# A transformer layer on eight cores: C projected in plain f32, gates moved beside V, softmax divided after the values

## The diff under test

C becomes eight units of 128 output channels with the raw f32 weights stationary and a plain f32 copy of the 78-token window (`xcwin`) moving, so nothing of its weights is split and nothing is turned. VectorE multiplies the result by the reciprocal root into the convolution's input. The gate tiles ga 1, gs 0 and gs 1 move into the V stage, which takes four tiles ahead of each V unit; two more ring slots (`rawy`) open there, and the copy of the own columns (`xoh`, `xol`) goes. In the attention one tile follows each head. The exponentials are turned undivided; after eight heads TensorE spreads their reciprocals over the rows of the outputs (`inv`) and VectorE multiplies. The root of the second feed-forward norm (`troot`) is taken two tiles later than it was.

```diff
-RING, XRING = 4, 8
+RING, YRING, XRING = 4, 2, 8
+PLAIN = ("C",)
+FILLS = [(1, 1)] * 6 + [(1, 0)] * 2
...
-V_AND_OWN = [tile for m in range(KT) for tile in (OWN_TILES[2 * m - 4:2 * m - 2] if m >= 2 else []) + [("V", m, 0)]]
+V_AND_OWN = [tile for m in range(KT) for tile in (OWN_TILES[4 * m - 8:4 * m - 4] if m >= 2 else []) + [("V", m, 0)]]
...
+def place_tiles():
+    opens = [0] * RING + [MORE_FROM] * YRING + [TAIL] * XRING
+    last, uses, out = [-1] * len(opens), [0] * len(opens), []
+    for t in range(len(WTILES)):
+        freed = {s: before - (AHEAD if WTILES[before][0] not in PLAIN else 0) if before >= 0 else s - len(opens)
+                 for s, before in enumerate(last) if opens[s] <= t}
+        s = min(freed, key=freed.get)
...
-        steps.extend(conv_steps("B", g, some(g - 2, ("S", g - 2))) + [("Cturn", g)] + some(g - 2, ("Sown", g - 2)) + conv_steps("C", g))
+        steps.extend(conv_steps("B", g, some(g - 2, ("S", g - 2))) + [("C", g)] + some(g - 2, ("Sown", g - 2)) + conv_steps("C", g))
...
+    for i in range(0, HEADS, 2):
+        one, two = FILLS[i // 2]
+        steps.append(("score", i))
+        if i and i % (HEADS // HALVES) == 0:
+            steps.append(("sums", i // (HEADS // HALVES) - 1))
+        steps.extend([("vt", KT - 1)] if i == 0 else [("turn", i - 2)])
+        steps.append(("exp", i))
+        fill_in(one)
+        steps.append(("score", i + 1))
+        if i:
+            steps.append(("turn", i - 1))
+        steps.append(("exp", i + 1))
+        fill_in(two)
+        if i:
             give(i - 2)
+    steps.extend([("turn", HEADS - 2), ("sums", 1)])
+    fill_in(1)
+    steps.append(("turn", HEADS - 1))
+    fill_in(len(fill))
+    give(HEADS - 2)
...
-    both(("ffa2", 0), ("ffb2", 0), {1: [("tx", 1), ("tsq", 0, 1), ("trs", 0)]})
+    both(("ffa2", 0), ("ffb2", 0), {1: [("tx", 1), ("tsq", 0, 1)], 3: [("troot", 0)], 4: [("trs", 0)]})
...
                     act.activation(xh[:, k, :], h[:, k, :], ACT.Copy, scale=gain(n, k)).then_inc(xhi_ready, 1)
+                    if n:
+                        ins = act.activation(xcwin[:, k, :], h[:, k, C0:STREAM], ACT.Copy, scale=gain(n, k))
...
+                elif kind == "inv":
+                    act.wait_ge(inv_given, c + 1)
+                    wait(act, o_ready, c)
+                    act.activation(oaf[:, :], bank(INV_BANK, 4 * OWN), ACT.Copy).then_inc(inv_copied, 1)
...
+                    dve.tensor_tensor(xp[:, c % 2, HIST:HIST + CWIN], bank(7, CWIN), rs1[:, C0:STREAM], ALU.mult).then_inc(c_in, 1)
...
-                    link(dve.reciprocal(rinv[0:OWN, i % 4:i % 4 + 1], rsum[0:OWN, i % 4:i % 4 + 1]))
-                    dve.tensor_scalar(pr[0:OWN, i % 2, :], pr[0:OWN, i % 2, :], rinv[0:OWN, i % 4:i % 4 + 1], None, ALU.mult).then_inc(pn_ready, 1)
+                elif kind == "sums":
+                    dve.wait_ge(p_ready, per * (c + 1))
+                    dve.reciprocal(rinv[0:OWN, per * c:per * (c + 1)], rsum[0:OWN, per * c:per * (c + 1)]).then_inc(inv_ready, 1)
...
+                    dve.tensor_tensor(by_head(oaf), o_pairs(), by_head(oaf), ALU.mult).then_inc(o_scaled, 1)
...
+            def plain_unit(i):
+                t = UNITS[i].first
+                w, _ = raw_of(t)
+                raw_ready(pe, t)
+                pe.wait_ge(xcwin_ready, 1)
+                for k in range(KT):
+                    ins = pe.matmul(bank(7, CWIN), w[:, k * P:(k + 1) * P], xcwin[:, k, :], start=k == 0, stop=k == KT - 1)
+                ins.then_inc(w_used, 1)
...
+                elif kind == "inv":
+                    for j in range(per // 2):
+                        for a in range(2):
+                            h_ = per * c + 2 * j + a
+                            ins = pe.matmul(ps[HD * a:HD * a + HD, INV_BANK * BANK + j * OWN:INV_BANK * BANK + (j + 1) * OWN],
+                                            rinv[0:OWN, h_:h_ + 1].to_broadcast([OWN, HD]), ident[0:OWN, 0:OWN], start=True, stop=True)
+                    ins.then_inc(inv_given, 1)
```

More of the change, by code:

```diff
@@ L80 @@
 SLOT = KT * P
-RING, XRING = 4, 8
+RING, YRING, XRING = 4, 2, 8
 SLOTS = 4
 AHEAD = 3
-C1_GROUP = 2
+K1_GROUP = 2
 EARLY_K = 2
@@ L99 @@
 SUM_AT = 6
[L102 to L105 removed]
+COL_OWN, COL_HALF, COL_Q = 0, 1, 2
+PLAIN = ("C",)
+FILLS = [(1, 1)] * 6 + [(1, 0)] * 2
 class Unit:
@@ L117, in __init__ @@
         self.first, self.last = tiles[0], tiles[-1]
-EMPTIED_BY = {"ffa": "dve", "ffb": "dve", "ffo": "dve", "dtf": "dve", "x": "dve", "B": "dve", "C": "act", "z": "act",
+EMPTIED_BY = {"ffa": "dve", "ffb": "dve", "ffo": "dve", "dtf": "dve", "x": "dve", "B": "dve", "C": "C", "z": "act",
               "K": "dve", "V": "dve", "q": "act", "ga": "act", "gs": "act", "ba": "dve", "bs": "dve", "wo": "dve",
               "ffa2": "act", "ffb2": "dve", "ffo2": "dve"}
-OWN_TILES = [(kind, c, i) for kind, c in (("q", 0), ("q", 1), ("ga", 0)) for i in range(KT * WIDE // SLOT)]
-V_AND_OWN = [tile for m in range(KT) for tile in (OWN_TILES[2 * m - 4:2 * m - 2] if m >= 2 else []) + [("V", m, 0)]]
+OWN_TILES = [(kind, c, i) for kind, c in (("q", 0), ("q", 1), ("ga", 0), ("ga", 1), ("gs", 0), ("gs", 1)) for i in range(KT * WIDE // SLOT)]
+V_AND_OWN = [tile for m in range(KT) for tile in (OWN_TILES[4 * m - 8:4 * m - 4] if m >= 2 else []) + [("V", m, 0)]]
 def list_units():
@@ L157, in list_units @@
         add("B", g)
+        if g:
+            add("C", g)
         add("x", (g, 0))
-        if g == C1_GROUP:
+        if g == K1_GROUP:
             add("K", 1)
-            add("C", 1, width=WIDE)
         add("z", g, width=GW)
@@ L165, in list_units @@
             add("K", 0)
-            add("C", 0, width=WIDE)
+            add("C", 0)
     for m in range(EARLY_K, KT):
@@ L175, in list_units @@
         units.append(Unit(kind, n, of, (KT,) if kind == "V" else nks, P if kind == "V" else WIDE, EMPTIED_BY[kind]))
-    for kind, c in (("ga", 1), ("gs", 0), ("gs", 1), ("bs", 0), ("bs", 1)):
+    for kind, c in (("bs", 0), ("bs", 1)):
         add(kind, c, 2 * KT if kind == "bs" else KT, WIDE)
@@ L191 @@
 OWN_FIRST = AT["q", 0]
-LATE_FIRST = AT["ga", 1]
+LATE_FIRST = AT["bs", 0]
 TAIL = UNITS[LATE_FIRST].first
-def slot_of(t):
[L198 to L214, removed]
+SPLIT_TILES = [t for t, tile in enumerate(WTILES) if tile[0] not in PLAIN]
+SPLIT_BELOW = [sum(s < t for s in SPLIT_TILES) for t in range(len(WTILES) + 1)]
+MORE_FROM = min(UNITS[OWN_FIRST].tiles) + 3
+def place_tiles():
[5 more added lines that the diff above has]
+        s = min(freed, key=freed.get)
+        uses[s] += 1
+        out.append((s, last[s], uses[s]))
+        last[s] = t
+    return out
+PLACED = place_tiles()
+def slot_of(t):
+    return PLACED[t][0:2]
+USES = [uses for _, _, uses in PLACED]
 def count_emptied():
-    done, out = {"act": 0, "dve": 0}, []
+    done, out = {"act": 0, "dve": 0, "C": 0}, []
     for u in UNITS:
@@ L226 @@
 EMPTIED = count_emptied()
[L229 to L243, removed]
 CONVS = [c for g in range(GROUPS) for c in (("B", g), ("C", g), ("x", (g, 0)), ("x", (g, 1)))]
@@ L263, in splits @@
         between = list(between)
-        while low[0] < min(upto, len(WTILES)) - behind:
+        upto = SPLIT_BELOW[min(upto, len(WTILES))]
+        while low[0] < upto - behind:
             if high[0] <= low[0]:
-                steps.append(("hi", high[0]))
+                steps.append(("hi", SPLIT_TILES[high[0]]))
                 high[0] += 1
-            steps.append(("lo", low[0]))
+            steps.append(("lo", SPLIT_TILES[low[0]]))
             low[0] += 1
@@ L271, in splits @@
             between = []
-        while high[0] < min(upto, len(WTILES)):
-            steps.append(("hi", high[0]))
+        while high[0] < upto:
+            steps.append(("hi", SPLIT_TILES[high[0]]))
             high[0] += 1
@@ L372, in make_schedule @@
             unit("K", 0)
-            unit("C", 0, [("rows3",)])
+            steps.extend([("C", 0), ("rows3",)])
             continue
         if g == 1:
-            in_parts("B", 1, KT // 2, [("Cturn", 0)] + conv_steps("C", 0), [("rows4",), ("rows5",)])
-        steps.extend(conv_steps("B", g, some(g - 2, ("S", g - 2))) + [("Cturn", g)] + some(g - 2, ("Sown", g - 2)) + conv_steps("C", g))
+            in_parts("B", 1, KT // 2, conv_steps("C", 0), [("rows4",), ("rows5",)])
+        steps.extend(conv_steps("B", g, some(g - 2, ("S", g - 2))) + [("C", g)] + some(g - 2, ("Sown", g - 2)) + conv_steps("C", g))
         made = [("Tb", g - 1, 0), ("Tb", g - 1, 1)] + conv_steps("x", (g, 0), [("T", g - 1, 0), ("T", g - 1, 1)])
@@ L380, in make_schedule @@
         unit("x", (g, 0), made)
-        if g == C1_GROUP:
+        if g == K1_GROUP:
             unit("K", 1)
-            unit("C", 1)
         unit("z", g, [("T", g - 1, 2), ("T", g - 1, 3)] + some(g - 2, ("Yr", g - 2)) + [("lfx",)] * (g == 1))
@@ L404, in make_schedule, with fill_in @@
             steps.append(("evac", i))
```

(188 more changed lines are left out.)

38 lines of the change are left out of this document (15 added, 23 removed).

## The program it belongs to

```python
h = h + 0.5 * swiglu(rmsnorm(h, norm_ffn1), ffn1_w_in, ffn1_w_out)
u = rmsnorm(h, norm_mix)
z, xbc, dt, q, k, v, f, g_ssm, g_attn = split(u @ w_in)   # xbc: x 2048, B 1024, C 1024 channels
xs, bm, cm = split(causal_conv4(xbc))                     # 8 groups of 128 states for B and C
o_ssm = group_rmsnorm(ssd(xs, dt, bm, cm) * silu(z))
s = q @ k.T * 64 ** -0.5 + c_q - c_k                      # 16 heads of 64, c = cumsum(log_sigmoid(f))
o_attn = softmax(where(causal, s, -inf)) @ v
h = h + (sigmoid(g_ssm) * (o_ssm @ w_br_ssm) + sigmoid(g_attn) * (o_attn @ w_br_attn)) @ w_out
h = h + 0.5 * swiglu(rmsnorm(h, norm_ffn2), ffn2_w_in, ffn2_w_out)
y = rmsnorm(h, norm_final)                                # y, k, v, logf, states are returned
```

## The kernel as it stood

| | before |
|---|---|
| median of three runs | 951.78 us (951.51 to 952.88) |
| profiled execution | 953.38 us; span of its slowest core 951.6 us |
| TensorE busy | 928.8 us (98%), 7015 matmuls |
| VectorE busy | 610.0 us (64%) |
| ScalarE busy | 478.5 us (50%) |
| GpSimd busy | 82.0 us (9%) |
| HBM read | 141.96 MB |

### One profiled run, no edit

How to read it: one execution, slowest core, us unless ns; L and a number is a source line. 1 busy time by engine, 2 the same in 40 slices (tenths; PEclk the granted TensorE clock), 3 DMA queues, 4 the chain that set the end, 5 groups by cost and what they waited for, 6 DMA issues and landing times.

```text
span 951.6 us, 17216 instructions; the slowest of 8 cores (946.6 to 951.6 us)
## 1 busy us (share of the span) xinstructions
PE 928.8 (98%) x7015; PEld 841.9 (88%) x7015; DVE 610.0 (64%) x859; ACT 478.5 (50%) x753; POOL 82.0 (9%) x98
## 2 busy tenths in 40 slices
PE   7999999999999999998999999999999999999996
PEld 7999999999999999997989999999988766556663
DVE  5654434343444433887886888886575588989986
ACT  5332222222222221666657777774434477788865
POOL 0110011100110011310101111110300000000000
PEclk8999999999999999999999999999999999999999
DMA  8332322233322411446446453342374598899994
GB/s 238 111 96 89 112 89 79 70 119 98 94 70 84 123 56 45 142 134 167 162 115 217 152 171 103 121 116 74 89 156 140 171 318 281 239 332 327 330 328 148
DMA packets 43158, 145.25 MB, mean 153 GB/s; under 512 B 5540, under 2 KB 6324, under 8 KB 43080
## 3 DMA queue, kind: packets, MB, share of 16 engines
q1 hardware_dynamic: 41348, 139.74, 47.8%
q0 software_dynamic: 1488, 4.24, 1.9%
q10 hardware_dynamic: 244, 0.17, 0.1%
HBM read 141.96 MB, written 2.17 MB: 151 GB/s over the span
## 4 chain that ended last, share of the span: by engine, by line
PE 86%; DVE 5%; DMA 4%; ACT 3%; issue 2%; SPq 0%; DVEq 0%; ACTq 0%
PE ps L1556 63%; PE ps L1585 14%; DMA rawx<-w 3%; PE ps L1534 3%; DVE wl L1297 2%; PE ps L1728 2%; ACT wh L987 2%; PE ps L1776 1%; DMA h<-x 1%; PE ps L1805 1%; PE ps L1779 1%; PE ps L1718 0%; PE ps L1737 0%; DVE rs L1327 0%; PE ps L1735 0%
## 5 line engine op out<-in xcount | busy, mean ns | idle before, releaser
L1556 PE MATMUL ps<-xh,wh 128*128 128x264 f32 (+1 forms) x1360 | 281.6, 288 | 4.0 <-DVE xl L1309 4.0
L1297 DVE TENSOR_TENSOR wl<-raw,wh 128x1024 fp32r<-128x1024 f32 (+2 forms) x189 | 231.0, 1231 | 82.9 <-ACT wh L987 81.4
L1556 PE MATMUL ps<-xh,wl 128*128 128x264 f32 (+1 forms) x1360 | 278.0, 286 | 0.0
L1556 PE MATMUL ps<-xl,wh 128*128 128x264 f32 (+1 forms) x1360 | 277.8, 286 | 0.0
L987 ACT ACTIVATE wh<-raw 128x1024 fp32r<-128x1024 f32 (+2 forms) x189 | 188.7, 1006 | 132.8 <-PE ps L1556 108.7
L1556 PEld LDWEIGHTS ps<-xh,wh 128*128 128x128 f32 (+1 forms) x1360 | 213.1, 189 | 6.5 <-DVE xl L1309 4.7
L1556 PEld LDWEIGHTS ps<-xl,wh 128*128 128x128 f32 (+1 forms) x1360 | 211.4, 188 | 0.0
L1556 PEld LDWEIGHTS ps<-xh,wl 128*128 128x128 f32 (+1 forms) x1360 | 211.1, 189 | 0.0
L1297 DVE TENSOR_TENSOR wl<-rawx,wh 128x1024 fp32r<-128x1024 f32 x72 | 86.3, 1220 | 9.1 <-ACT wh L987 8.4
L987 ACT ACTIVATE wh<-rawx 128x1024 fp32r<-128x1024 f32 x72 | 75.0, 1055 | 11.9 <-PE ps L1585 5.7
L1407 DVE SCALAR_TENSOR_TENSOR cvt<-xp,par_s,cvt 128x528 f32<-128x528 f32 (+1 forms) x96 | 63.0, 656 | 22.9 <-ACT cvt L1084 20.7
(11 more groups left out here) (261 smaller groups left out, 1200.6 us busy)
## 6 DMA issues: line engine op xcount, KB each, us to landing
raw<-w SPq DMA_DIRECT2D x157, 512.0 KB, 4.8
rawx<-w SPq DMA_DIRECT2D x72, 512.0 KB, 11.1
raw<-w SPq DMA_DIRECT2D x24, 384.0 KB, 3.1
raw<-w SPq DMA_DIRECT2D x10, 256.0 KB, 2.8
vt<-vadd SPq DMA_DIRECT2D x5, 512.0 KB, 8.5
h<-x SPq DMA_DIRECT2D x3, 528.0 KB, 8.2
kT<-kadd SPq DMA_DIRECT2D x4, 296.0 KB, 6.2
sini_s<-sini POOLq DMA_DIRECT2D x8, 128.0 KB, 4.7
```

Source lines behind the costliest of these rows:

```text
L1297: dve.tensor_tensor(wl[:, t % SLOTS, 0:n], src, wh[:, t % SLOTS, 0:n].bitcast(F32), ALU.subtract).then_inc(rest_dve, 1)
L1556: ins = pe.matmul(bank(pair(i) + a, HALF, mrows), w[:, s, k * P:k * P + mrows], x[:, k, a * HALF:(a + 1) * HALF], start=k == 0 and w is wh ...
```

## Timing with the edit

The kernel now needs 1.9% more time.

The changed kernel takes 968.85 us (median of six runs, 967.60 to 972.61) against 951.59 us of the kernel before, a ratio of 1.0188 with a 95% interval of 1.0169 to 1.0208: 17.3 us slower where 8.5 us faster were forecast.

The account below looks back on a forecast made before the run. The prediction took TensorE to bound the kernel: 6.0 us from its shrunken stream, 1.5 from C's stall and 1.0 from loads running ahead sum to 8.5 us less, 943.3 us, between 938.5 and 948.0.

Parts of the forecast that it names:

- TensorE bounds the kernel, so its gaps and its stream decide: Whole kernel: TensorE is busy in 98% of the span; other engines' work counts only where TensorE waits for them.
- The first scores stand right behind the last V unit without a tile to cover its emptying: Seam from V stage to attention: this exposed emptying cancels the 1.7 us gained from the first turn's removed division wait.
- Moving the gate tiles into the V stage: V stage and attention: twelve tiles cost and save 1.39 us each; loads running ahead gain 1.0 us.
- Plain f32 matmuls of C at 0.068 us each: Projection of C: 64 matmuls cost about 4.6 us, against 11.1 us plus 0.6 of turns, removing 7.1 us.
- Half of C's stall: Ahead of C's first unit: of its 2.8 us wait for low weight parts, 1.5 us goes.
- The spread of the reciprocals: Attention: spreading the reciprocals adds 16 plain f32 matmuls to TensorE's stream, 1.1 us.
- The strongest way to the slower side: Attention: head pairs wait about 1 us each, reciprocals' chain idles TensorE 3 us; 954 us; slower by over 0.2%: 0.04.

## Review

### Why the prediction was wrong

The main cause of the slowdown is a load that was asked for too late. The first eight tiles of the tail were given slots that open only when the last V unit has ended. VectorE takes its steps in order, and the low parts of three of these tiles stand in its list before the emptying of that V unit (the step that takes its result out of TensorE's bank), for which the first scores of the attention wait. So TensorE lay idle for 13.1 us, most of it while the tiles came from DMA, and ran the next matmuls at a granted clock of 0.50 (first scores 2.26 us, later ones 1.16). With the first six of those tiles put into the ring and the two slots beside it, which come free earlier, and nothing else changed, the kernel fell from 968.85 to 954.65 us. The Trainium skill, "TensorE: Matmul & The Clock Gate", section "Architectural detail: the array is 16× 32×32, not 1× 128×128", calls the instruction queues of ScalarE and VectorE strict first in, first out; the trace agrees, as VectorE stayed idle until the first of these low parts could start at 776.65 us, although the last V unit had ended at 770.3 us and its emptying was ready.

A second change of slots, with two new slots beside the ring opened four tiles later, gave 4.0 us alone, and both changes of slots together 18.25 us (950.60 us). Between the forecast of 943.3 us and the 968.85 us measured lie 25.6 us: these 18.25, 6.6 for the new C, which alone gained 2.0 us where 8.6 were counted, and 0.7 us for all other terms.

Point by point:

- *TensorE bounds the kernel, so its gaps and its stream decide.* This held. What failed was the list of gaps.
- *The first scores stand right behind the last V unit without a tile to cover its emptying; against the removed wait for the division, zero in sum.* This step failed and carries most of the error. With the tiles in the ring, so that VectorE is free, the exposed emptying costs 0.8 us; in the changed kernel it cost 13.1. The prediction did not ask what else stood in VectorE's list before it, nor where the placement put the tiles that this list needs.
- *Moving the gate tiles into the V stage costs there what it saves later, and lets the loads run ahead, 1.0 us.* The last part failed for the whole stretch ahead. The fourth q tile went to one of the two new slots, which wait for the last state-space outputs; the sync engine, which issues the loads in order, stood there for 15.7 us with every later load behind it. With the two new slots opened four tiles later, alone, the kernel took 964.87 us, 4.0 less. At the far end the step was right: the chain closes with 26.36 us of TensorE where it had awaited DMA, and with both changes of slots together the last 379 matmuls of core 2 took 78.8 us in place of 79.8, the 1.0 us that was counted.
- *Plain f32 matmuls of C at 0.068 us each, 4.6 us for 64, so 7.1 us less.* This step failed too: the size was wrong by a factor of three, and the sign with it. The price was taken from turns, which are one instruction each. A plain f32 matmul is two in the trace: 128 instructions, 0.109 us each, 13.9 us in all against 11.7 before. Two instructions in place of one make a factor of two; why each of them takes 1.6 times a turn's 0.068 us, no run here shows. The trace of before had the hint: ten instructions for five f32 matmuls of the state update.
- *Half of C's stall, 1.5 us.* This was too small. Nearly all of it went (2.6 us), and the low clock with it. With the new C alone the kernel took 949.59 us, so C gained 2.0 us where 8.6 were counted.
- *The spread of the reciprocals costs 1.1 us.* Right: 0.51 and 0.54 us for the two halves.
- *The strongest way to the slower side: each pair of heads waits about 1 us, and the chain of the reciprocals idles TensorE.* The sign of the result was the one named there, but not the cause. With both changes of slots together, and the heads as the change has them, the kernel takes 950.60 us. What is left of this way: the wait of 1.0 us to a pair is there in the last two of the eight pairs, which have one tile each, 2.1 us in all; and from 820 to 860 us, with the branch and output products, TensorE is idle for 2.5 to 3.9 us on cores 0, 2, 4 and 7, where it was 3.0 before: at most 0.9 us more, not 3.

With both changes of slots together the kernel is about level with the one before (1.0 us less, ratio 0.9990, 0.9980 to 1.0000), while C alone gains 2.0 us. So the gates in the V stage, the undivided exponentials and the later root cost about 1.0 us together, even with their loads in time. The difference is small but clear: nine of the ten runs with C alone are faster than every run with both changes of slots. The traces show the removed wait for the division and the shorter end on one side, and the exposed emptying, the reciprocals and the waits of the last heads on the other. These parts, the later root among them, were not run by themselves.

### What to carry to other kernels

When work is moved across a seam, follow the loads too: for each of the first tiles behind the seam, ask which slot it gets, what opens that slot, and whose ordered list waits for the tile. One tile that is loaded late can hold an emptying that has nothing to do with it, and through it the busiest engine. Price a new matmul from rows of the same kind and type, counting instructions per matmul, and not from transposes of the same width.

### What the runs showed of the hardware

- A plain f32 matmul with 128 x 128 weights and 78 columns takes 0.218 us here, as two instructions (the new C, 1.74 us for eight); an f32 turn through 128 columns of weights and 74 columns moving takes 0.068 us as one; 512 columns of fp32r take 0.232 us. Here f32 at 78 columns costs almost as much as fp32r at 512.
- After 13.1 us without a matmul TensorE's granted clock was 0.50 (1.2 of 2.4 GHz) for the first scores, and 1.00 again from 789 us, 5.6 us after they began. The four next groups (scores, mask rows, turn, two tiles) took 2.6 us longer than the same groups in the run with the first tail tiles in the ring. There, after a gap of 0.8 us, the clock stayed at 1.00.
- The first of eight loads of 512 KB, issued together into an idle queue at 770.31 us, was ready for ScalarE at 775.56 us, 5.3 us later. That is what a tile missing at this seam cost before any engine could touch it.
